# Gated stage of a two-layer encoder trunk: mixing weights as one 256-column operand, and other PSUM banks for the down product

## The edit

The high and low mixing weights lie side by side in one operand of 256 columns. For each token block, one matmul of v's high part by both (256 columns) and one of v's low part by the high weights (128 columns) replace three of 128 columns. The sums of the two halves are no longer made in PSUM: VectorE reads both halves, in two instructions for one. Mixing now fills two banks for each f (`scores` or `probs_t`). u goes to bank 1 in every event but one at the start, so the next u waits for the gelu before, and gelu starts when u is done and not when the mixing is. The down product goes round banks 0, 2 and 3; in the last group's second half it goes round 4, 5 and 6, begun for two tiles and not three ahead, and the norm's spread stands behind those two.

```diff
-        ws_hi = sb("ws_hi", ring_at + 2 * KB + 512, [P, P], F32R)
-        ws_lo = sb("ws_lo", ring_at + 3 * KB, [P, P], F32R)
+        ws_parts = sb("ws_parts", ring_at + 2 * KB + 512, [P, 2 * P], F32R)
+        ws_hi, ws_lo = ws_parts[:, 0:P], ws_parts[:, P:2 * P]
+        mix = [t[:, :].rearrange("p (t n) -> p t n", t=4) for t in (scores, probs_t)]
+        def u_bank(start, f):
+            return bank[3] if start and f == 1 else bank[1]
+        def g_free(last, d):
+            used = [e for e in range(d) if g_at(last, e) == g_at(last, d)]
+            return used[-1] + 1 if used else 0
+        def g_at(last, d):
+            return 4 + (d - KT) % 3 if last and d >= KT else (0, 2, 3)[d % 3]
...
                 def share(h, n, f):
...
-                        ge(pe, s.added, it * 16 + down_free(phase, d))
-                    product(bank[down_bank(phase, d)][:, :], w(slot, n * P, (n + 1) * P),
+                        ge(pe, s.added, it * 16 + g_free(last, d))
+                    product(bank[g_at(last, d)][:, :], w(slot, n * P, (n + 1) * P),
...
                     for n in range(ahead):
                         share(h, n, 0)
+                    if ahead:
+                        pe.wait_ge(mix_done, it * 8 + 8)
+                        spread(norm + 1, 0)
                     pe.wait_ge(s.lo, it * 4 + (2 * h + 2))
...
-                    spread(norm + 1, 0)
-                    down(1, ahead=3)
+                    down(1, ahead=2)
...
                 def u(f):
                     pe.wait_ge(v_gelu, (CB - 1) * BLOCKS + 2 * f + 2)
-                    project([bank[2 * f + 1][:, :]], f, it * 4 + (B_G + f), h, 0, None, hooks)
+                    if not start:
+                        pe.wait_ge(s.act, it * 4 + (2 * h + f))
+                    project([u_bank(start, f)[:, :]], f, it * 4 + (B_G + f), h, 0, u_done, hooks)
...
+                ge(pe, mix_done, it * 8 + 2 * (2 * h + f) - 2)
                 for t in range(4):
-                    product(bank[2 * f][:, t * P:(t + 1) * P], (v_hi[h][:, t, ch], v_lo[h][:, t, ch]),
-                            (ws_hi[:, :], ws_lo[:, :]), True, True, s.mm if t == 3 else None)
+                    pe.matmul(mix[f][:, t, :], v_hi[h][:, t, ch], ws_parts[:, :], start=True, stop=True, skip_group_check=True)
+                    mm = pe.matmul(mix[f][:, t, 0:P], v_lo[h][:, t, ch], ws_hi, start=False, stop=True, skip_group_check=True)
+                mm.then_inc(s.mm, 1)
...
-                    act.wait_ge(s.mm, it * 4 + (j + 1))
-                    act.activation(atmp[f][:, :], bank[2 * f + 1][:, :], ACT.Gelu_apprx_tanh).then_inc(s.act, 1)
+                    act.wait_ge(u_done, it * 4 + (j + 1))
+                    ge(act, s.full, it * 4 + (j - 1))
+                    act.activation(atmp[f][:, :], u_bank(isinstance(it, int) and it == 0 and j < 2, f)[:, :], ACT.Gelu_apprx_tanh
+                                   ).then_inc(s.act, 1)
...
-                    dve.scalar_tensor_tensor(tiled(mixed[:, :]), tiled(bank[2 * f][:, :]), g_col,
+                    dve.scalar_tensor_tensor(tiled(mixed[:, :]), mix[f][:, :, 0:P], g_col,
                                              bs[:, None, :].broadcast_to([P, 4, P]), ALU.mult, ALU.add).then_inc(mix_done, 1)
-                    dve.wait_ge(mix_done, it * 4 + (j + 1))
+                    dve.wait_ge(mix_done, it * 8 + (2 * j + 1))
+                    dve.scalar_tensor_tensor(tiled(mixed[:, :]), mix[f][:, :, P:2 * P], g_col,
+                                             tiled(mixed[:, :]), ALU.mult, ALU.add).then_inc(mix_done, 1)
+                    dve.wait_ge(mix_done, it * 8 + (2 * j + 2))
```

More of the change, by code:

```diff
@@ L248, in trunk @@
         mix_done = sem("mix_done")
+        u_done = sem("u_done")
         class Hidden:
@@ L315, in trunk, with mean_bank @@
         norm_bank = bank[7]
+        def mean_bank(n, h):
+            return bank[3] if (n, h) == (1, 0) else norm_bank
         def down_bank(phase, d):
@@ L783, in mean @@
                 for t in range(HALF // P):
-                    mm = pe.matmul(norm_bank[:, t:t + 1], tmp[0][:, t * P:(t + 1) * P], ones[:, 0:1], start=True, stop=True)
+                    mm = pe.matmul(mean_bank(n, h)[:, t:t + 1], tmp[0][:, t * P:(t + 1) * P], ones[:, 0:1], start=True, stop=True)
                 mm.then_inc(mean_done, 1)
@@ L825, in share @@
                     slot = per - 2 + f
-                    phase = phase_of(False, last)
                     if f == 0:
-                        ge(pe, s.added, it * 16 + down_free(phase, d))
-                    product(bank[down_bank(phase, d)][:, :], w(slot, n * P, (n + 1) * P),
+                        ge(pe, s.added, it * 16 + g_free(last, d))
+                    product(bank[g_at(last, d)][:, :], w(slot, n * P, (n + 1) * P),
                             (hi[:, f, toks(h)], lo[:, f, toks(h)]), f == 0, f == 1, s.down if f == 1 else None)
@@ L862, in hidden @@
                     make(3)
-                    spread(norm + 1, 0)
-                    down(1, ahead=3)
+                    down(1, ahead=2)
             def gmlp_event(it, h, f, s, hooks):
+                start = isinstance(it, int) and it == 0 and h == 0
                 def u(f):
                     pe.wait_ge(v_gelu, (CB - 1) * BLOCKS + 2 * f + 2)
-                    project([bank[2 * f + 1][:, :]], f, it * 4 + (B_G + f), h, 0, None, hooks)
-                start = isinstance(it, int) and it == 0 and h == 0
+                    if not start:
+                        pe.wait_ge(s.act, it * 4 + (2 * h + f))
+                    project([u_bank(start, f)[:, :]], f, it * 4 + (B_G + f), h, 0, u_done, hooks)
                 if not start:
@@ L877, in gmlp_event @@
                     u(1)
+                pe.wait_ge(v_gelu, CB * BLOCKS)
                 pe.wait_ge(vs_lo, it * 8 + (4 * h + 4))
@@ L1209, in std @@
                 act.wait_ge(mean_done, NH2 * n + h + 1)
-                act.activation(std_col[:, :], norm_bank[:, 0:HALF // P], ACT.Sqrt, bias=eps[:, 0:1], scale=1.0 / D
+                act.activation(std_col[:, :], mean_bank(n, h)[:, 0:HALF // P], ACT.Sqrt, bias=eps[:, 0:1], scale=1.0 / D
                                ).then_inc(std_done, 1)
@@ L1281, in gmlp @@
                 ge(act, s.mm, it * 4)
-                act.activation(ws_hi[:, :], ws_raw[:, :], ACT.Copy).then_inc(ws_hi_done, 1)
+                act.activation(ws_hi, ws_raw[:, :], ACT.Copy).then_inc(ws_hi_done, 1)
                 def event(j):
                     f = j % 2
-                    act.wait_ge(s.mm, it * 4 + (j + 1))
-                    act.activation(atmp[f][:, :], bank[2 * f + 1][:, :], ACT.Gelu_apprx_tanh).then_inc(s.act, 1)
+                    act.wait_ge(u_done, it * 4 + (j + 1))
+                    ge(act, s.full, it * 4 + (j - 1))
+                    act.activation(atmp[f][:, :], u_bank(isinstance(it, int) and it == 0 and j < 2, f)[:, :], ACT.Gelu_apprx_tanh
+                                   ).then_inc(s.act, 1)
                     hi_of_event(s, it, j, y_hi)
@@ L1633, in split_product, with adds @@
                                   ALU.subtract).then_inc(s.lo, 1)
-            def adds(s, it, phase):
+            def adds(s, it, last):
                 def add(h, n):
@@ L1638, in add @@
                     dve.wait_ge(s.down, it * 16 + (d + 1))
-                    dve.tensor_tensor(x[:, n, toks(h)], bank[down_bank(phase, d)][:, :], x[:, n, toks(h)],
+                    dve.tensor_tensor(x[:, n, toks(h)], bank[g_at(last, d)][:, :], x[:, n, toks(h)],
                                       ALU.add).then_inc(s.added, 1)
@@ L1654, in gmlp @@
                 dve.wait_ge(ws_hi_done, it + 1)
-                dve.tensor_tensor(ws_lo[:, :], ws_raw[:, :], r32(ws_hi[:, :]), ALU.subtract).then_inc(ws_lo_done, 1)
+                dve.tensor_tensor(ws_lo, ws_raw[:, :], r32(ws_hi), ALU.subtract).then_inc(ws_lo_done, 1)
                 def event(j):
@@ L1673, in gmlp @@
                 if last:
-                    last_half(s, it, adds(s, it, "last"), lambda: event(3))
+                    last_half(s, it, adds(s, it, True), lambda: event(3))
                     return
                 event(3)
-                add = adds(s, it, None)
+                add = adds(s, it, False)
                 for h in range(NH2):
```

## The program it belongs to

```python
def gmlp_mixer(h, w_in, v_gain, w_s, b_s, w_out):
    uv = jax.nn.gelu(h @ w_in)
    u, v = jnp.split(uv, 2, axis=-1)                 # 2048 channels each
    v = rms_norm(v, v_gain)
    v = v.reshape(bsz, nb, SGU_BLOCK, SGU_GROUPS, SGU_GROUP_DIM)   # blocks of 128 tokens, 8 groups of 256 channels
    w = w_s * mask.astype(w_s.dtype)[None]           # one 128 x 128 matrix for each group
    v = jnp.einsum('gpq,bnqgc->bnpgc', w, v) + b_s.T[None, None, :, :, None]
    y = u * v.reshape(bsz, seq, GMLP_HIDDEN)
    return y @ w_out
```

## Where the time went without the edit

| | |
|---|---|
| median of three runs | 2644.88 us (2644.27 to 2647.23) |
| profiled execution | 2652.98 us, span 2651.2 us |
| TensorE busy | 2520.0 us, 95% of the span |
| VectorE, ScalarE, GpSimd busy | 51%, 28%, 49% |
| gated stage, 255 to 555 us | TensorE busy 300.0 of 300 us; VectorE 169.3 us; granted clock 1.00 |
| TensorE waits, 207 to 640 us | 4.2 us at the start of the mixing, 1.5 us on the low part of the first mixing weights, 2.5 us before a norm at 634 us, 0.2 us twice |
| TensorE in 634 to 636 us, then 636 to 638 us | busy 0.19 of 2 us at clock 0.96, then busy 2.00 of 2 us at clock 0.50 |

### Its profile

How to read it: one execution, slowest core, us unless ns; L and a number is a source line. 1 busy time by engine, 2 the same in 40 slices (tenths; PEclk the granted TensorE clock), 3 DMA queues, 4 the chain that set the end, 5 groups by cost and what they waited for, 6 DMA issues and landing times. The chain is left out here.

```text
span 2651.2 us, 35441 instructions
## 1 busy us (share of the span) xinstructions
PE 2520.0 (95%) x11808; PEld 2081.7 (79%) x11808; DVE 1364.3 (51%) x2279; ACT 746.3 (28%) x1378; POOL 1295.5 (49%) x1020
## 2 busy tenths in 40 slices
PE   6999999999999999999879999999889999999997
PEld 5887888887788888888767777777767888888886
DVE  6215555557544343333766666676675344433336
ACT  3112111124211111111365555655642111111113
POOL 3323332223777777777311122221125877776776
PEclk9999999999999999999989999999989999999998
DMA  3323221211111111111100011111001111111111
GB/s 125 115 80 108 73 75 53 70 34 44 52 48 47 55 56 63 47 47 48 58 24 27 34 42 42 42 40 35 18 35 44 56 47 47 49 55 63 55 48 64
DMA packets 62730, 143.55 MB, mean 54 GB/s; under 512 B 6448, under 2 KB 16832, under 8 KB 59856
## 3 DMA queue, kind: packets, MB, share of 16 engines
q1 hardware_dynamic: 45136, 119.71, 13.8%
q10 hardware_dynamic: 17536, 23.07, 2.5%
HBM read 130.13 MB, written 12.63 MB: 54 GB/s over the span
## 5 line engine op out<-in xcount | busy, mean ns | idle before, releaser
L548 POOL TENSOR_SCALAR w_hi<-raw 128x1024 fp32r<-128x1024 f32 x80 | 89.7, 1121 | 863.3 <-PE bank L753 584.8
L581 POOL TENSOR_SCALAR a_hi<-raw_block 128x512 fp32r<-128x512 f32 x256 | 176.5, 689 | 391.1 <-PE bank L753 282.5
L1689 DVE TENSOR_TENSOR tmp<-bank,tmp 128x512 f32<-128x512 f32 x116 | 80.2, 692 | 544.7 <-PE bank L753 544.7
L584 POOL TENSOR_TENSOR a_lo<-raw_block,a_hi 128x512 fp32r<-128x512 f32 x256 | 349.2, 1364 | 20.5
L1306 ACT ACTIVATE tmp<-bank 128x512 f32<-128x512 f32 x116 | 69.6, 600 | 711.2 <-PE bank L753 711.2
L751 PE MATMUL bank<-T_hi,a_hi 128*128 128x512 f32 x672 | 261.8, 390 | 2.1 <-POOL a_hi L581 1.0
L753 PE MATMUL bank<-T_hi,a_lo 128*128 128x512 f32 x672 | 261.5, 389 | 0.0
L752 PE MATMUL bank<-T_lo,a_hi 128*128 128x512 f32 x672 | 261.5, 389 | 0.0
L751 PE MATMUL bank<-B_hi,a_hi 128*128 128x512 f32 x576 | 224.6, 390 | 0.0
L753 PE MATMUL bank<-B_hi,a_lo 128*128 128x512 f32 x576 | 224.2, 389 | 0.0
L752 PE MATMUL bank<-B_lo,a_hi 128*128 128x512 f32 x576 | 224.1, 389 | 0.0
(11 more groups left out here) (193 smaller groups left out, 6278.5 us busy)
## 6 DMA issues: line engine op xcount, KB each, us to landing
raw_block<-f_blocks_in SPq DMA_DIRECT2D x176, 256.0 KB, 2.6
raw<-w_units_in SPq DMA_DIRECT2D x80, 512.0 KB, 3.2
d_raw<-f_down_in SPq DMA_DIRECT2D x22, 1024.0 KB, 4.7
v_raw<-v_scratch ACTq DMA_DIRECT2D x16, 512.0 KB, 4.1
bias<-rel_scratch ACTq DMA_DIRECT2D x8, 640.0 KB, 3.7
x<-x_t_in SPq DMA_DIRECT2D x16, 256.0 KB, 6.6
v_scratch<-atmp ACTq DMA_DIRECT2D x16, 256.0 KB, 2.6
v_scratch<-full ACTq DMA_DIRECT2D x16, 256.0 KB, 2.5
```

Source lines behind the costliest of these rows:

```text
L548: pool.tensor_scalar(w_hi[slot][:, :], raw[r][:, :], 1.0, 1.0, ALU.mult, ALU.mult).then_inc(w_split, 1)
L581: pool.tensor_scalar(out, full, 1.0, 1.0, ALU.mult, ALU.mult).then_inc(made, 1)
L584: pool.tensor_tensor(out, full, r32(hi), ALU.subtract).then_inc(made, 1)
L1689: dve.tensor_tensor(dst, src[:, :], dst, ALU.add).then_inc(w.cadd, 1)
```

## Expected

The prediction took TensorE to bound the gated stage and summed 2644.9 - 12.5 (mixing) + 19 (waits in down(0)) + 1 (last group) = 2652 us, range 2636 to 2666 us.

## Timing with the edit

Slower: a run takes 0.77% more time than it did.

The changed kernel took 2664.48 us (2662.63 to 2670.59, four runs) against 2644.57 us for the kernel before, a ratio of 1.0077 with a 95% interval of 1.006 to 1.0095: 19.9 us slower. The profiled execution took 2665.25 us, span 2663.4 us. TensorE was busy 2516.2 us (before 2520.0), and VectorE 1390.9 us (1364.3).

What follows compares the result with a forecast made beforehand.

Steps and rivals of the forecast that it cites:

- every microsecond of TensorE counts in this stage: Gated stage, 255 to 555 us: TensorE is never idle, so work removed from its stream and new waits count in full.
- eight matmuls in place of twelve save 0.4 us an event, 12.5 us in all: Mixing in the gated stage: 1.29 us falls to about 0.9 us, removing some 12.5 us over 32 events.
- the wait is 2.7 us of idle TensorE, 19 us over seven groups: down(0), fourth tile: the first add takes 6.6 us against a need at 3.9, idling TensorE 2.7 us per group.
- the clock might fall behind each wait, at some 10 us: After the down(0) waits: if half clock follows each one, some 10 us come on top, the top of the range.
- one u bank costs next to nothing: u product and gelu: gelu started early ends about when the mixing does, so the single bank costs next to nothing.
- the last group loses about 1 us: Last group of the gated stage: fewer shares begun ahead may lose 1 us more.
- with a wait of 1 us or none the time would be 2636 us: Strongest opposing case, down(0): the product keeps pace beside the split, giving 2636 us; chance of a faster kernel 0.28.

## Review

### Why the prediction was right in its direction, and short by 12 us

**The main cause.** The change made the kernel 19.9 us slower because the down product went round three PSUM banks. TensorE then waited 2.2 us in each of seven groups, at the fourth tile, for VectorE's first add, which stands behind the work of event 3. With five banks in place of three, and else only the two waits that the shared banks then need, the stage took 389.7 and not 413.8 us, and the kernel 2645.65 us, level with the kernel before, which took 2647.51 us in those runs (ratio 0.9994, 0.9983 to 1.0004). The kernel before with three banks in place of four, and nothing else, became 7.5 us slower.

**What made the add so late** was a second thing, and it was forecast: pushed back by VectorE's second read of the mixing (0.75 us), VectorE's product of u and the mixed v in event 3 met GpSimd's split of the next weights and took 2.69 us where it takes 0.69 us alone. With that split moved behind the first down half, still with three banks, TensorE's wait was 0.2 us and the kernel took 2646.45 us. So either remedy brings the kernel level with the one before, and neither makes it faster. The product started 0.25 us after the split's second operation and ended 0.54 us after it; in the kernel before it started 0.53 us ahead of that operation and took 0.99 us. The Trainium skill, "SBUF — State Buffer", section "SBUF: two separate sides", says that of an operation of VectorE with two SBUF inputs and one of GpSimd that reads SBUF, the one that starts first holds off the other for the whole of its instruction; the trace agrees, with the product at 2.69 us beside the split and 0.69 us without it.

**Where the 19.4 us of the stage come from.** Per group, from event 3's first read to the next group's, the changed kernel saves 1.47 us (49.15 less 47.68, the length with five banks) and loses 2.5 us to the wait of 2.20 us and the restart behind it: 49.15 - 1.47 + 2.5 = 50.18. Five groups lose 1.6 us more to the half clock: 51.77. So seven waits are 17.5 us and five slow stretches 8.0 us; the saving of 1.47 us in six groups and some 0.8 us in the last gives back about 9.6 us; the first group loses 1.7 us and the end of the last half 1.9 us. Together 19.5 us. All of these are read in one execution of each kernel.

**Step by step.**

- That every microsecond of TensorE counts in this stage: right. It had no wait there before, and each new wait showed in the time.
- That eight matmuls in place of twelve save 0.4 us an event, 12.5 us in all: right in the rows of an event, 0.87 us after and 1.29 us before, but about 9.6 us in the stage. The saving in a group was 1.47 us and not four times 0.42, as the u after event 0 now waits a little for gelu (1.13 us from the start of that event's mixing to the next u), and the first group had none. In the total it was seen only in part: with five banks the old mixing cost 3.2 us more.
- That the wait is 2.7 us of idle TensorE, 19 us over seven groups: right in kind, a little high; it was 2.20 us, about 2.5 us with the restart, 17.5 us in all.
- That the clock might fall behind each wait, at some 10 us, was kept for the top of the range and left out of the sum. That is the term that was mis-sized, put at nothing in the sum: it did fall, after five of seven waits, for 8 us. The row for it was there, a stretch at 0.50 behind a wait of 2.5 us, and the forecast wait was longer than that. With 8 us more the sum would have come to 2660 us. The other 4 us are smaller misses that partly cancel: 2.9 us less saved by the mixing, 1.7 us more at the stage's start, 0.9 us more at its end, 1.5 us less in the waits.
- That one u bank costs next to nothing: right in the middle of the stage, wrong at the start of the stage, which was not looked at. There the first two u products are made together, in banks 1 and 3, and the third goes to bank 1 again. The new line makes it wait for a count of two gelus. The first gelu, of bank 1, ended at 218.85 us; the second, of bank 3, ScalarE runs behind its rounding of y for event 0, in program order (timelines of ScalarE and TensorE after):

```profile
218.25 0.60 ACT L1314 ACTIVATE atmp<-bank 128x512 f32<-128x512 f32 x1
222.12 0.63 ACT L1291 ACTIVATE y_hi<-full 128x512 fp32r<-128x512 f32 x1 [3.27 <-DVE full L1658]
222.66 0.58 ACT L1314 ACTIVATE atmp<-bank 128x512 f32<-128x512 f32 x1
```

```profile
223.45 0.47 PE L770 MATMUL bank<-T_hi,w_hi 128*128 128x512 f32 x1 [2.74 <-issue]
```

TensorE waited 2.74 us, once. So by these rows it is the count in the new line that costs this wait, and not the bank, which had been read before the wait began; that a lower count would save it is not shown, as no run had one. Net of the quicker mixing the first group was 1.7 us longer (18.43 against 16.78 us from its first read to event 3's). Against the run of the kernel before with three banks alone, whose lines are the same up to there, it was 3.0 us longer (15.44 us): there the clock stayed at 1.00, and in the other two it stood near half from 226 to 228 us.

- That the last group loses about 1 us: its end was 1.9 us longer. TensorE waits there 2.25 us for the low part of y (0.2 us before), with two tiles begun ahead in place of three and a second read in VectorE's chain.
- That with a wait of 1 us or none the time would be 2636 us: too low. With five banks there was no such wait, and the stage was 4.7 us shorter than before, not 12.5: of some 10 us saved, the start and the end of the stage took back 3.6 us, and a wait of that run's own 1.8 us.

### What to carry to other kernels

When PSUM banks are handed from one product to another, work out when the bank is needed again and when its reader gets to it in its own program order; a kernel whose reader has been just in time has no bank to give, and three banks alone cost 7.5 us here. Any work put ahead of a chain also moves the chain against the other engines, and a VectorE operation of 0.69 us can become one of 2.7 us because it now meets GpSimd. In a stage where TensorE never waits, a wait of 2 us should be priced with the slow clock that a wait of that size shows elsewhere in the same trace.

### What the runs showed of the hardware that was not expected

- The clock behind a wait was not the same each time: after waits of 2.20 us it stood at 0.50 in five of seven groups and stayed at 1.00 in two; after waits of 1.1 us, six of them from 255 to 555 us in the kernel before with three banks, it stayed at 1.00. A wait of 1.54 us at the start of the mixing in the kernel before, which ended at 223.66 us, was followed by 0.56 from 226 to 228 us.
- Of VectorE's operations beside the split only those with two SBUF tensors were held up. The second read of the mixing, which takes one tensor from PSUM and one from SBUF, ran from 444.57 us wholly beside GpSimd's two operations of the split, but for 0.1 us between them, at its usual 0.75 us, while the product that followed took 2.69 us. With the split moved, an add of a PSUM tile to x at 256.28 us ran wholly inside the split's second operation (254.95 to 257.40 us) and took its usual 0.69 us.
- A pair of mixing matmuls, 256 and 128 columns, each with weights of its own, takes 0.22 us of the stream (0.87 us for four pairs), hardly more than two of 128 columns at 0.11 us each; so two can stand for three.
